# Six weight slots instead of four in a hybrid encoder layer, paid for with score buffers and rotary tables

**Profile.** How to read it: one execution, slowest core, us unless ns; L and a number is a source line. 1 busy time by engine, 2 the same in 40 slices (tenths; PEclk the granted TensorE clock), 3 DMA queues, 4 the chain that set the end, 5 groups by cost and what they waited for, 6 DMA issues and landing times.

```text
span 2331.6 us, 40503 instructions; the slowest of 8 cores (2306.9 to 2331.6 us)
## 1 busy us (share of the span) xinstructions
PE 2259.3 (97%) x12980; PEld 1128.0 (48%) x12980; DVE 1362.7 (58%) x2355; ACT 793.7 (34%) x1532; POOL 465.1 (20%) x825
## 2 busy tenths in 40 slices
PE   5999999999999999999999999999999999999996
PEld 3564544445444455445444445444454455554443
DVE  3455665466654666556754576645765467666644
ACT  2123541234422344124441144312443135444311
POOL 2122331232311222003210031101320023213101
PEclk9999999999999999999999999999999999999998
DMA  8999987888777954545335453355524453433442
GB/s 164 191 173 215 222 175 157 146 243 224 174 206 168 293 140 139 177 154 181 112 125 172 145 181 105 118 169 168 178 93 149 154 192 126 130 116 112 136 168 100
DMA packets 131995, 378.34 MB, mean 162 GB/s; under 512 B 12352, under 2 KB 12864, under 8 KB 131792
## 3 DMA queue, kind: packets, MB, share of 16 engines
q1 hardware_dynamic: 92624, 260.08, 33.7%
q0 software_dynamic: 38736, 115.65, 25.6%
q10 hardware_dynamic: 432, 0.02, 0.0%
HBM read 396.94 MB, written 51.38 MB: 192 GB/s over the span
## 4 chain that ended last, share of the span: by engine, by line
PE 89%; DMA 7%; issue 1%; ACT 1%; DVE 1%; POOL 1%; SPq 0%; DVEq 0%; POOLq 0%; ACTq 0%
PE ps L603 47%; PE ps L615 25%; PE ps L714 5%; PE ps L639 3%; PE ps L644 2%; DMA WGU<-wgu1b 2%; DMA WGU<-wgu 2%; PE ps L679 2%; PE ps L626 2%; PE ps L667 1%; PE ps L691 1%; DMA WD<-wd 1%; DMA XS<-wgu 1%; DMA IDB<-ident 0%; PE ps L656 0%
## 5 line engine op out<-in xcount | busy, mean ns | idle before, releaser
L603 PE MATMUL ps<-XNT,WGU 128*128 128x512 bf16 (+2 forms) x5984 | 1271.4, 369 | 29.0 <-DMA WGU<-wgu 15.2
L603 PEld LDWEIGHTS ps<-XNT,WGU 128*128 128x128 bf16 x5984 | 576.5, 98 | 642.7 <-issue 59.8
L615 PE MATMUL ps<-WD,HID 128*128 128x512 bf16 x2816 | 638.6, 379 | 3.9 <-DMA WD<-wd 2.9
L734 ACT ACTIVATE TH<-ps 128x512 f32<-128x512 f32 (+1 forms) x374 | 213.2, 570 | 1016.9 <-PE ps L603 1016.9
L820 DVE SCALAR_TENSOR_TENSOR SG<-TH,ps 128x512 bf16<-128x512 f32 (+1 forms) x374 | 244.1, 653 | 417.2 <-ACT TH L734 416.4
L837 DVE SCALAR_TENSOR_TENSOR H<-ps,H 128x512 f32<-128x512 f32 x512 | 348.5, 688 | 201.2 <-PE ps L615 199.1
L615 PEld LDWEIGHTS ps<-WD,HID 128*128 128x128 bf16 x2816 | 269.8, 98 | 327.3 <-issue 16.7
L825 DVE TENSOR_TENSOR HID<-ps,SG 128x512 bf16<-128x512 f32 (+1 forms) x374 | 246.8, 660 | 146.7 <-PE ps L603 120.8
L1037 POOL TENSOR_SCALAR SS<-SS 128x1 f32<-128x1 f32 x128 | 37.4, 292 | 1071.0 <-ACT JUNK L741 1064.6
L791 ACT ACTIVATE P<-SC,NM 128x385 bf16<-128x385 f32 (+1 forms) x256 | 153.6, 603 | 91.6 <-DVE NM L893 90.6
L888 DVE SCALAR_TENSOR_TENSOR SC<-ps,MASK 128x384 f32<-128x384 f32 (+1 forms) x256 | 127.9, 541 | 47.6 <-PE ps L667 47.3
(11 more groups left out here) (75 smaller groups left out, 1237.0 us busy)
## 6 DMA issues: line engine op xcount, KB each, us to landing
WGU<-wgu2b SPq DMA_DIRECT2D x146, 512.0 KB, 3.9
WGU<-wgu1b SPq DMA_DIRECT2D x136, 512.0 KB, 4.3
WGU<-wgu POOLq DMA_DIRECT2D x70, 512.0 KB, 9.8
WD<-wd2b SPq DMA_DIRECT2D x69, 512.0 KB, 4.6
WD<-wd1b SPq DMA_DIRECT2D x61, 512.0 KB, 5.1
out<-H POOLq DMA_DIRECT2D x32, 512.0 KB, 5.5
WD<-wd POOLq DMA_DIRECT2D x30, 512.0 KB, 9.4
H<-x POOLq DMA_DIRECT2D x27, 512.0 KB, 7.2
```

What stands on the lines that cost most here:

```text
L603: i = e.matmul(out=PS[bank(*s)][:, 0:nn], lhsT=w[:, 0 if kind == "gate" else 1, k, :], rhs=XNT[ps % 2][:, k, o:o + nn], start=(k == 0), st ...
L615: i = e.matmul(out=PS[bank(*s)][:], lhsT=HID[:, hid_slot(ps, c), li * 128:(li + 1) * 128], rhs=WD[:, ci, nh * 512:(nh + 1) * 512], start=( ...
L734: e.activation(out=TH[:, k % 2, 0:nn], in_=PS[bank(*s)][:, 0:nn], func=AF.Tanh, scale=0.5).then_inc(tanh_done, 1)
```

**Old kernel.**

| | before |
|---|---|
| median of the timed runs | 2340.11 us (2334.32 to 2458.59) |
| time of the profiled execution | 2333.5 us |
| its span, slowest core (core 6) | 2331.6 us; the eight cores 2306.9 to 2331.6 us |
| PE, DVE, ACT, POOL busy | 2259.3, 1362.7, 793.7, 465.1 us |
| mean granted TensorE clock by core | 0.992 to 0.996 |
| PE idle before line 603 (gate, up) until a weight transfer ended | 15.2 us (wgu), 10.0 us (wgu1b), 0.5 us (wgu2b) |
| PE idle before line 615 (down) until a weight transfer ended | 2.9 us (wd) |
| PE idle before line 626 until the identity matrix was there | 10.3 us |

**Computes.**

```python
h = h + 0.5 * swiglu(rms_norm(h, ffn1_norm[l]), ffn1_w_gate[l], ffn1_w_up[l], ffn1_w_down[l])
u = rms_norm(h, mix_norm[l]) @ w_in[l]
q, k, v, pc = jnp.split(u, [512, 640, 768], axis=-1)
q, k = partial_rope(q), partial_rope(k)          # first 16 of 64 dimensions
a = window_attention(q, k, v, sink_logits[l])    # 8 heads, 2 kv heads, +-128 tokens, sink in max and denominator
p = multiscale_pool(pc, pool_w[l], pool_scale[l])
h = h + jnp.concatenate([a, p], axis=-1) @ w_out[l]
h = h + 0.5 * swiglu(rms_norm(h, ffn2_norm[l]), ffn2_w_gate[l], ffn2_w_up[l], ffn2_w_down[l])
out = rms_norm(h, final_norm)
```

**Modification.** WGU gets six slots instead of four, so a chunk's load may start when the chunk six before is done, and six chunks are asked for before the first pass. The memory comes from SC (four score rows instead of eight; the mask step now waits for the exponential four rows before), from COS and SIN (16 tiles instead of 32, two refills of eight tiles each in passes 7 and 10) and from NX (the pooling writes its intermediate into MIXT). The first three loads of down weights move from places 7.2, 8.2 and 9.2 of pass 0 to 3.2, 4.2 and 7.2. In SC and P the sink's column stands before the scores for the first two pairs of a tile and behind them for the others.

```diff
+GS = 6
@@ order()
-    yield ("load_gu", 3)
+    for n in range(3, GS):
+        yield ("load_gu", n)
...
-                places.append((x + 0.1, ("load_gu", s * NCH + u[2] + 4)))
+                places.append((x + 0.1, ("load_gu", s * NCH + u[2] + GS)))
...
-            places += [(7.2, ("load_wd", 0, 0)), (8.2, ("load_wd", 0, 1)), (9.2, ("load_wd", 0, 2)), (AT["tables"], ("load_const", 3)), (AT["pool"], ("load_const", 1))]
+            places += [(3.2, ("load_wd", 0, 0)), (4.2, ("load_wd", 0, 1)), (7.2, ("load_wd", 0, 2)), (AT["tables"], ("load_const", 3)), (AT["pool"], ("load_const", 1))]
...
+        if s in (7, 10):
+            places.append((30.5, ("next_tables", {7: 16, 10: 24}[s])))
@@ build_program()
-        WGU = sb("WGU", [128, 4, 2 * 8 * 128], BF16)
+        WGU = sb("WGU", [128, GS, 2 * 8 * 128], BF16)
-        COS = sb("COS", [128, NT, 8], F32)
-        SIN = sb("SIN", [128, NT, 8], F32)
+        COS = sb("COS", [128, 16, 8], F32)
+        SIN = sb("SIN", [128, 16, 8], F32)
-        NX = sb("NX", [128, 4, 128], BF16)
-        SC = sb("SC", [128, 8, 385], F32)
+        SC = sb("SC", [128, 4, 388], F32)
@@ scalar_program(), exp
-                        e.activation(out=P[:, h, 384 - n:385], in_=SC[:, h, 384 - n:385], func=AF.Exp, scale=-1.0,
+                        e.activation(out=P[:, h, 386 - n - (c < 2):386 + (c > 1)],
+                                     in_=SC[:, c % 2 * 2 + kv, o - (c < 2):o + n + (c > 1)], func=AF.Exp, scale=-1.0,
@@ vector_program(), score
-                        h = kv * 4 + c
-                        if k >= 8:
-                            e.wait_ge(exp_done, k - 7)
+                        if k >= 4:
+                            e.wait_ge(exp_done, k - 3)
                         e.wait_ge(*full(*s, kv))
-                        e.scalar_tensor_tensor(out=SC[:, h, 384 - n:384], in0=PS[bank(*s, kv)][:, 0:n], scalar=-0.125,
+                        e.scalar_tensor_tensor(out=SC[:, c % 2 * 2 + kv, o:o + n], in0=PS[bank(*s, kv)][:, 0:n], scalar=-0.125,
@@ pool_program(), load_gu
-                    if n < 4:
-                        e.wait_ge(h_first[n + 2 if n in (1, 2) else n], 16)
+                    if n < GS:
+                        e.wait_ge(h_first[n + 2 if n in (1, 2) else min(n, 4)], 16)
                     else:
-                        e.wait_ge(*full(*last_up(n - 4)))
-                        if gu_keep(*divmod(n - 4, NCH)):
-                            e.wait_ge(*gu_stored(n - 4))
+                        e.wait_ge(*full(*last_up(n - GS)))
+                        if gu_keep(*divmod(n - GS, NCH)):
+                            e.wait_ge(*gu_stored(n - GS))
@@ pool_program(), mean
-                        e.tensor_tensor(out=NX[:], in0=UP[:, :, u:u + 128], in1=bc(NW[:], 2, 128), op=ALU.mult)
+                        if t > 1:
+                            e.wait_ge(*full("out", t - 2, 1))
+                        e.tensor_tensor(out=MIXT[:, t % 2, 4:8, :], in0=UP[:, :, u:u + 128], in1=bc(NW[:], 2, 128), op=ALU.mult)
@@ sync_program()
+                elif kind == "next_tables":
+                    t = s[1]
+                    e.wait_ge(roped, t - 8)
+                    e.dma_start(out=COS[:, t % 16:t % 16 + 8, :], in_=cos_d[:, t:t + 8, :]).then_inc(tables_in, 16)
+                    e.dma_start(out=SIN[:, t % 16:t % 16 + 8, :], in_=sin_d[:, t:t + 8, :]).then_inc(tables_in, 16)
```

More of the change, by code:

```diff
@@ L435, in build_program @@
         out_stored = [sem(f"out{i}_stored") for i in range(HS)]
-        gu_cast = [sem(f"gu{i}_cast") for i in range(4)]
-        gu_in = [sem(f"gu{i}_in") for i in range(4)]
-        gu_kept = [sem(f"gu{i}_kept") for i in range(4)]
+        gu_cast = [sem(f"gu{i}_cast") for i in range(GS)]
+        gu_in = [sem(f"gu{i}_in") for i in range(GS)]
+        gu_kept = [sem(f"gu{i}_kept") for i in range(GS)]
         wd_cast, wd_in, wd_kept = sem("wd_cast"), sem("wd_in"), sem("wd_kept")
@@ L480, in gu_ready @@
             cast = gu_cast_load(*divmod(n, NCH))
-            k = len([m for m in range(n % 4, n + 1, 4) if gu_cast_load(*divmod(m, NCH)) == cast])
-            return (gu_cast if cast else gu_in)[n % 4], 16 * k
+            k = len([m for m in range(n % GS, n + 1, GS) if gu_cast_load(*divmod(m, NCH)) == cast])
+            return (gu_cast if cast else gu_in)[n % GS], 16 * k
         def gu_stored(n):
-            return gu_kept[n % 4], 16 * len([m for m in range(n % 4, n + 1, 4) if gu_keep(*divmod(m, NCH))])
+            return gu_kept[n % GS], 16 * len([m for m in range(n % GS, n + 1, GS) if gu_keep(*divmod(m, NCH))])
         def wd_ready(n):
@@ L591, in tensor_program @@
                     n = gu_number(ps, c)
-                    w = WGU[:, n % 4, :].rearrange("p (g k j) -> p g k j", g=2, k=8)
+                    w = WGU[:, n % GS, :].rearrange("p (g k j) -> p g k j", g=2, k=8)
                     if kind == "gate":
@@ L676, in tensor_program @@
                     to = psb(*s)
-                    k0 = 384 - 128 * len(block_of(t)) + 128 * j
+                    k0 = 386 - 128 * len(block_of(t)) + 128 * j
                     for h in range(8):
@@ L785, in scalar_program @@
                     n = 128 * len(block_of(t))
+                    o = 2 if c < 2 else 386 - n
                     if c == 0 and t > 0:
@@ L856, in vector_program @@
                     t = s[1]
-                    if t == 0:
-                        e.wait_ge(tables_in, 32)
+                    if t in (0, 16, 24):
+                        e.wait_ge(tables_in, {0: 32, 16: 64, 24: 96}[t])
                     b = PS[bank(*s)]
                     r = b[:, 0:160].rearrange("p (h s d) -> p h s d", s=2, d=8)
-                    cos, sin = bc(COS[:, t, :], 1, 10), bc(SIN[:, t, :], 1, 10)
+                    cos, sin = bc(COS[:, t % 16, :], 1, 10), bc(SIN[:, t % 16, :], 1, 10)
                     e.wait_ge(*full(*s))
@@ L892, in vector_program @@
                         e.wait_ge(*free(*s, kv))
-                    e.tensor_reduce(out=NM[:, t % 2, c:8:4], in_=SC[:, c:8:4, 384 - n:385], axis=AX.X,
+                    e.tensor_reduce(out=NM[:, t % 2, c:8:4], in_=SC[:, c % 2 * 2:c % 2 * 2 + 2, o - (c < 2):o + n + (c > 1)], axis=AX.X,
                                     op=ALU.min).then_inc(least_done, 1)
@@ L902, in vector_program @@
                     for h in range(8):
-                        i = e.tensor_scalar(out=P[:, h, 384 - n:384], in0=P[:, h, 384 - n:384], scalar1=RD[:, t % 2, h:h + 1],
+                        i = e.tensor_scalar(out=P[:, h, 386 - n:386], in0=P[:, h, 386 - n:386], scalar1=RD[:, t % 2, h:h + 1],
                                             scalar2=None, op0=ALU.mult)
@@ L907, in vector_program @@
                     e.wait_ge(small_in, 32)
-                    e.tensor_scalar(out=SC[:, :, 384], in0=SINK[:], scalar1=-1.0, scalar2=None,
-                                    op0=ALU.mult).then_inc(sink_set, 1)
+                    for pair in range(2):
+                        e.tensor_scalar(out=SC[:, 2 * pair:2 * pair + 2, 1], in0=SINK[:, pair:8:4], scalar1=-1.0, scalar2=None,
+                                        op0=ALU.mult)
+                        i = e.tensor_scalar(out=SC[:, 2 * pair:2 * pair + 2, 386], in0=SINK[:, 2 + pair:8:4], scalar1=-1.0,
+                                            scalar2=None, op0=ALU.mult)
+                    i.then_inc(sink_set, 1)
                     e.wait_ge(sink_set, 1)
@@ L945, in pool_program @@
                     ps, c = divmod(n, NCH)
-                    if n < 4:
-                        e.wait_ge(h_first[n + 2 if n in (1, 2) else n], 16)
-                    else:
-                        e.wait_ge(*full(*last_up(n - 4)))
-                        if gu_keep(*divmod(n - 4, NCH)):
-                            e.wait_ge(*gu_stored(n - 4))
-                    e.dma_start(out=WGU[:, n % 4, :], in_=wgu_d[PASSES[ps][0]][c]).then_inc(gu_cast[n % 4], 16)
+                    if n < GS:
+                        e.wait_ge(h_first[n + 2 if n in (1, 2) else min(n, 4)], 16)
+                    else:
+                        e.wait_ge(*full(*last_up(n - GS)))
+                        if gu_keep(*divmod(n - GS, NCH)):
+                            e.wait_ge(*gu_stored(n - GS))
+                    e.dma_start(out=WGU[:, n % GS, :], in_=wgu_d[PASSES[ps][0]][c]).then_inc(gu_cast[n % GS], 16)
                 elif kind == "load_wd" and s[1] < 4 * NPASS and wd_cast_load(*divmod(s[1], 4)):
@@ L1021, in pool_program @@
                         e.wait_ge(mean_step, stepped)
-                        if t > 1:
-                            e.wait_ge(*full("out", t - 2, 1))
-                        e.tensor_tensor(out=MIXT[:, t % 2, 4:8, :], in0=SE, in1=NX[:], op=ALU.add).then_inc(pooled, 1)
+                        e.tensor_tensor(out=MIXT[:, t % 2, 4:8, :], in0=SE, in1=MIXT[:, t % 2, 4:8, :], op=ALU.add).then_inc(pooled, 1)
                 elif kind == "through_in":
@@ L1073, in sync_program @@
```

(16 more changed lines are left out.)

**Forecast.** The matmul engine, busy for 97% of the span, was taken as the bound; 6 + 9 + 3 = 18 us off 2340 was the sum, and 2321 us the forecast, range 2305 to 2338 us.

**Effect.** Change in run time: +0.35%.

| | before | after |
|---|---|---|
| median of the timed runs on one chip, 17 each | 2335.01 us | 2342.30 us |
| ratio after to before, 95% interval | | 1.0035 (1.0023 to 1.0047) |
| profiled execution, span of the slowest core | 2331.6 us | 2339.3 us |
| PE busy, slowest core | 2259.3 us | 2263.7 us |
| PE idle until a gate/up chunk landed, slowest core | 25.7 us | 0 |

The change makes the kernel slower by about 8 us. The 2340.11 us given for the kernel before is the median of the first three of these 17 executions. In some executions of every kernel, that of before included, one pair of cores or one die has a mean granted clock of 0.986 or less and the time is at least 16 us longer; the medians and means in the table of the experiments leave those cores out, the ratios keep part of them, and so the intervals of the first four are wide.

A forecast was written before the change was run, and what follows sets the result against it.

The forecast's parts named there:

- its own sum of 18 us: Whole kernel: 6 us near 60 us, 9 us of later waits and 3 us of clock, off 2340 us.
- PE bounds the kernel: Whole span: PE is busy for 97%; the change can only take away gate/up waits and the lower clock behind them.
- The pool: PE's gate/up waits: 15.2 us for float32 chunks, 10.0 us for first-layer copies; about 25 us, 15 us expected to go.
- Up to 60 us the transfer engines are 0.90 busy: At the 8.7 us wait near 60 us, earlier asking fills the last tenth, 6 us; the 2.9 us wait near 104 us stays.
- The later waits: Later waits, 10.0 us of copies and 3.6 us of float32 chunks: asking two chunks earlier removes 9 us.
- The clock gives 3 us back: In the stretch with the longest later waits, granted clock is 0.91 over 40 us; getting it back gives about 3 us.
- The halved score buffer, the tables and the pooling cost nothing: Score work takes 3.2 us, its rows are needed again after 7 us; table refills and pooling's wait are off PE's path.
- The strongest way to the other side: Prefetch crowds row and down-weight loads at share 0.99, VectorE delays HID: about 2350 us; slower by over 2%: chance 0.03.

The follow-up runs named there:

- the first four: Against the kernel before: four slots, 1.0034; first down weights at old places, 0.9999; eight chunks asked for four ahead, 1.0039; passes 0 and 1 four ahead, 1.0018.

**Why the prediction was wrong.**

The main cause of the 8 us is one wait. Near 220 us, in the first down block of pass 1, PE stands still for 6.7 to 11.3 us, by core, until down weights land; before the change no core waited there. Their loads are issued near 200 us, on the slowest core 1.3 to 2.1 us later than before, into transfer engines that are fully busy in both kernels, but with six slots GpSimd has by then asked for further float32 weights. Between 205 and 215 us GpSimd's transfers take 66.5% of the engines (11.3% before) and SyncE's, to which the down loads belong, 37.1% (89.5% before); the last down load takes 27 to 30 us to land instead of 15 to 16. With eight of the 352 gate/up chunks asked for only four ahead the wait was 0 to 0.7 us and the loss was gone on the slower core of each pair (2323.3 us against 2324.4 before); with only those eight asked for six ahead the kernel took 1.0052 times the time of before (1.0035 to 1.0069) and PE waited 10.7 to 15.3 us; with the chunks six ahead but the second layer's weight copies moved behind the block the wait was gone and the ratio 0.9997 (0.9976 to 1.0019), though there the down loads were issued some us earlier too. Whether the 16 transfer engines or HBM behind them set the pace is open: no run separates the two.

The prediction was 2321 us, 19 us below the 2340 us that it started from (its own sum of 18 us gives 2322); over 17 executions the kernel before takes 2335.0 us and the changed one 2342.3 us. Point by point:

- *PE bounds the kernel, and only waits and the clock behind them can change.* Right. The span of the slowest core grew by 7.7 us, of which 4.4 us are PE's busy time, with the same matmuls at a lower clock, and 3.3 us its idle time.
- *The pool is the 25 us of waits for gate/up chunks, of which 15 us go.* More than that went: 25.7 us before, none after. **The step that failed is that this was taken as a gain.** It counted the wait that ends and put at nothing what the earlier load takes from others. The waits for down weights rose from 2.9 to 29.4 us on the slowest core. Down weights have only one set of rows in their buffer WD, which is loaded again when the block before is done, so the deeper prefetch doesn't bring their loads forward.
- *Up to 60 us the transfer engines are 0.90 busy, and filling them gives 6 us.* It gives nothing. The 8.7 us wait for a chunk became a 6.4 us wait for down weights, the 2.9 us wait near 104 us went, and 4.3 us came for a normalized tile: GpSimd, which works in order, stood 27.7 us before a down load until the old rows had been stored, and computes that tile's scale only behind it. When pass 1 begins, the slowest core of after is 0.2 us behind.
- *The later waits give 9 us.* They went, and came back under other names. With six ahead from pass 2 on only, PE waited for no chunk after 360 us, but 5.5 us for down weights and 7.0 us for a tile (12.5 us in all, where waits for chunks, down weights and tiles on the same core of the kernel before are 12.3 us), and the median was 2.8 us above before.
- *The clock gives 3 us back.* It rose where that was expected, from 0.91 to 0.96 between 500 and 540 us, but fell elsewhere with the new waits: it is 0.90 from 60 to 120 us (0.95 before) and 0.66 from 220 to 240 us (1.00 before). PE's busy time rose by 4.4 us.
- *The halved score buffer, the tables and the pooling cost nothing.* Right. With four slots and all of these kept the median was 0.7 us above before, within its spread, and the slower cores of the pairs took 2324.4 us in both.
- *The strongest way to the other side was that deeper prefetch crowds the down weights where the engines are full, and that VectorE delays HID.* The first half was the mechanism, named but left outside the range with its 2350 us. It was looked for near 500 us, where the share was 0.99, while the stretches from 60 to 120 us and from 180 to 240 us had shares of 1.00 and more. The second half didn't happen: VectorE idled 47.5 us before the mask step, as before.

The Trainium skill, DMA: Bandwidth & Descriptors, section "Issuing engines are not separate DMA queues", says that transfers begun by the scalar, sync or gpsimd engine all run on the same 16 transfer engines and interleave. The traces agree: the down loads are SyncE's, the added ones GpSimd's, and the last down load went from 15.5 to 30.1 us.

**What to carry to other kernels.**

In this kernel a deeper prefetch brought no bandwidth. Where the transfer engines are full, count it as a loan from the transfers with the least slack, which here were the down weights that can't be asked for until their rows are free; look at the time to landing and the need of those before the waits that go away. The runs suggest giving extra slots only to stretches in which the engines have idle time, or moving other traffic out of the block that needs its weights next, though none of them was faster than the kernel before. Count the waits for all weights together. An engine that issues loads in order brings everything behind a load forward too when that load stops waiting, and holds everything back when it waits.

**What the runs showed of the hardware.**

The two cores of a pair don't finish together. In nearly every execution that the table of experiments counts one core of a pair took about 2307 us and the other about 2324 us before the change, now one and now the other; with the changed kernel, on its chip, 2322 and 2336 us. The Trainium skill, HBM Reference, in its section "Specifications (TRN2)", says that the two cores of a domain share its bandwidth; the runs agree insofar as the difference goes by pairs, but no run with one core of a pair idle shows that this is the reason. The wait near 220 us stands on both cores of every pair, and the kernel's time is that of the later one.

One idle stretch of 11.3 us costs more than itself. The granted clock read 0.66 over the 20 us around it, the mean of a part at 1.2 GHz and the rest at 2.4 GHz; the stretch at the lower level, core 1 of the changed kernel:

```profile
224.00:236.00 12.00, 4.47 (x11) 1.65 (x12) 0.69 (x1) 0.94 (x2) 1.73 (x3) 0.50 1.02 310
```

The matmuls of a down product took up to 634 ns each there, where 379 is their median over the span. On this core the block turned a lead of 2.5 us into a lag of 10.9 us, 13.4 us in all, of which 11.3 are the wait.

Fully busy transfer engines don't write the same bytes all the time. At a share of about 1.0 they wrote 324 GB/s by the profile's count while SyncE's bfloat16 transfers had 89.5% of them, and 170 GB/s between 160 and 165 us, when only GpSimd's casting loads were under way (both core 6 of the kernel before). Such a load reads twice the bytes that it is counted with, so what it takes of the engines is not seen from its bytes but from its share.
